# Hybrid attention and S5 block on eight cores: squares, root, S5 read order, last rows and block rate changed in stage 2

### What does this kernel compute?

```python
h = rmsnorm(x, g_norm) * (1 + scale) + shift            # x: (4, 8192, 1024)
q, k, v, f, z_a, u, z_b, g_a, g_b = split(h @ w_in)
y_a = forgetting_attention(q, k, v, log_sigmoid(f + b_f))   # 8 heads of 64, causal
y_a = y_a * silu(z_a)
y_b = gelu(s5_ssm(u, ...))                                  # 32 groups of 16 channels
y_b = y_b * sigmoid(y_b @ w_glu + b_glu) * silu(z_b)
merged = sigmoid(g_a) * (y_a @ w_up_a) + sigmoid(g_b) * (y_b @ w_up_b)
x = x + gate * (merged @ w_out)
out = x * rsqrt(mean(x * x, -1) + 1e-6) * g_final
```

### What was edited?

1. The rate at which block matmuls are planned into slots goes from 0.36 to 0.42; a matmul costs 0.22 of credit.
2. The squares of rows that are complete before attention ends are done on VectorE; the later ones stay on ScalarE.
3. The root on ScalarE and the reciprocal on VectorE go; GpSimd makes mean plus epsilon, and raises it to the power -0.5.
4. The S5 output is no longer copied into natural order (`natural`); the GLU product reads it as it lies, and the last multiplication of `zb` reads one operand with a stride and writes natural order.
5. In the last block each row tile gets its root, its scaling and its store by itself.

```diff
+RATE_5, RATE_B = 0.22, 0.42
-DVE_OPS = {..., "nat": 4, ..., "fin": 5}
+DVE_OPS = {..., "fin": 1, "sq": 1}
...
     def rate(s, kind):
-        return (0.22 if kind in ("S", "W", "Y") else 0.36) if s <= W.NSLOT else 0.95
+        return (RATE_5 if kind in ("S", "W", "Y") else RATE_B) if s <= W.NSLOT else 0.95
...
         elif kind == "glu" and key[2] == 0:
-            ready = max(ready, due["nat", key[1]] + 2)
+            ready = max(ready, W.end["za", key[1], 3] + 1)
...
-            if kind == "za" and key[2] == 2:
-                due["nat", key[1]] = e
-                dve.append((e, 4, ("nat", key[1])))
...
             if key[3] == 1:
-                act.append((e + 2, 2, ("sq", key[1], key[2])))
-                if key[2] == 3:
-                    act.append((e + 3, 3, ("rt", key[1])))
-                    dve.append((e + 4, 5, ("fin", key[1])))
+                if e < W.NSLOT - 3:
+                    W.sq_dve.add(key[1:3])
+                    dve.append((e + 1, 4, ("sq", key[1], key[2])))
+                else:
+                    act.append((e + 2, 2, ("sq", key[1], key[2])))
+                if key[1] == NCH - 1:
+                    dve.append((e + 4, 5, ("fin", key[1], key[2])))
+                elif key[2] == 3:
+                    for t in range(4):
+                        dve.append((e + 4, 5, ("fin", key[1], t)))
...
+            def root(b, t=None):                                   # GpSimd
+                ...
+                pool.tensor_scalar(out=rstd[b % 2][:, cols], in0=ss2[b % 2][:, cols], scalar1=1.0 / D, scalar2=EPS, op0=ALU.mult, op1=ALU.add).then_inc(s_ms, 1)
+                pool.wait_ge(s_ms, n + 1)
+                pool.tensor_tensor(out=rstd[b % 2][:, cols], in0=rstd[b % 2][:, cols], in1=mhalf[:, cols], op=ALU.pow).then_inc(s_rs, 1)
...
                 if b >= 1:
+                    root(b - 1)
                     for t in range(4):
-                        pool.wait_ge(s_dve, dn["fin", b - 1] - 3 + t)
+                        pool.wait_ge(s_dve, dn["fin", b - 1, t])
...
-                    pool.wait_ge(s_dve, dn["nat", b])
+                    pool.wait_ge(s_dve, dn["zb", b, 3])
                     yb_in(b + 1)
...
             for t in range(4):                                     # last block
-                pool.wait_ge(s_dve, dn["fin", b] - 3 + t)
+                root(b, t)
+                pool.wait_ge(s_dve, dn["fin", b, t])
...
-                            pe.wait_ge(s_dve, dn["nat", b])
+                            pe.wait_ge(s_yb, 64 * (b + 1))
-                        wt, y = {"glu": (wgl, ybN), "ua": (wua, yag), "ub": (wub, ybg)}[kind]
+                        wt, y = {"glu": (wgl, ybP), "ua": (wua, yag), "ub": (wub, ybg)}[kind]
...
-                if kind == "rt":                                   # ScalarE
-                    ...
-                    return act.activation(out=rstd[b % 2][:], in_=ss2[b % 2][:], func=AF.Sqrt, scale=1.0 / D, bias=K.cst[:, 0:1])
...
-            def natural(b):
-                ...
-                for fc in range(4):
-                    v.inc(dve.tensor_copy(out=ybN[:, fc, :].rearrange("p (n j) -> p j n", j=8), in_=ybP[:, fc]))
...
-                v.inc(dve.tensor_tensor(out=ybg[:, fc, :], in0=tmp[fc % 2][:], in1=tmp[2 + fc % 2][:], op=ALU.mult))
+                v.inc(dve.tensor_tensor(out=ybg[:, fc, :].rearrange("p (n j) -> p n j", j=8), in0=tmp[fc % 2][:].rearrange("p (n j) -> p n j", j=8),
+                                        in1=tmp[2 + fc % 2][:].rearrange("p (j n) -> p n j", j=8), op=ALU.mult))
...
+            def square(b, t):                                      # VectorE
+                ...
+                v.inc(dve.scalar_tensor_tensor(out=junk[:], in0=xj[t][:], scalar=1.0, in1=xj[t][:], op0=ALU.mult, op1=ALU.mult,
+                                               accum_out=ss2[b % 2][:, t:t + 1]))
...
-                v.inc(dve.reciprocal(out=rstd[b % 2][:], in_=rstd[b % 2][:]))
```

More of the change, by code:

```diff
@@ L1111, in attn_tiles @@
     return tiles
-DVE_OPS = {"h": 2, "T": 1, "t1": 1, "t2": 1, "x": 4, "arg": 4, "yo": 1, "nat": 4, "za": 2, "zb": 3, "ua": 1, "ub": 2, "o": 1, "fin": 5}
+DVE_OPS = {"h": 2, "T": 1, "t1": 1, "t2": 1, "x": 4, "arg": 4, "yo": 1, "za": 2, "zb": 3, "ua": 1, "ub": 2, "o": 1, "fin": 1, "sq": 1}
 def plan():
@@ L1150, in plan @@
     W.before = {}
-    W.mm_at = []
+    W.sq_dve = set()
     slot, credit = 4, 0.0
@@ L1296, in stage2 @@
         yaT = sb("z_yaT", [128, 4, 512], BF16)
-        ybP = sb("z_ybP", [128, 4, 8, 64], BF16)
-        ybN = sb("z_ybN", [128, 4, 512], BF16)
+        ybP = sb("z_ybP", [128, 4, 512], BF16)
         yag = sb("z_yag", [128, 4, 512], BF16)
@@ L1309, in stage2 @@
         rstd = [sb(f"z_rstd{i}", [128, 4]) for i in range(2)]
-        yo = [sb(f"q_y{i}", [128, 512], BF16) for i in range(2)]
+        mhalf = sb("z_mhalf", [128, 4])
+        yo = [junk[:, 0:512], junk[:, 512:1024]]
         h1 = hTb[1][:].rearrange("p k n -> p (k n)")
@@ L1343, in stage2 @@
         s_bgl = K.sem("z_bgl")
+        s_ms = K.sem("z_mean")
+        s_rs = K.sem("z_rstd")
+        s_mh = K.sem("z_mhalf")
         s_gf = K.sem("z_gfin")
@@ L1420, in yb_in @@
                 for fc in range(4):
-                    pool.dma_start(out=ybP[:, fc], in_=K.y_d[:, fc * 128:(fc + 1) * 128, (NCH - 1 - b) * 64:(NCH - b) * 64].rearrange("j p n -> p j n")
+                    pool.dma_start(out=ybP[:, fc].rearrange("p (j n) -> p j n", j=8), in_=K.y_d[:, fc * 128:(fc + 1) * 128, (NCH - 1 - b) * 64:(NCH - b) * 64].rearrange("j p n -> p j n")
                                    ).then_inc(s_yb, 16)
+            def root(b, t=None):
+                cols = slice(0, 4) if t is None else slice(t, t + 1)
+                for i in (range(4) if t is None else (t,)):
+                    if (b, i) in W.sq_dve:
+                        pool.wait_ge(s_dve, dn["sq", b, i])
+                    else:
+                        pool.wait_ge(s_act, an["sq", b, i])
+                if b >= 2:
+                    pool.wait_ge(s_dve, dn["fin", b - 2, 3])
+                n = b + (t or 0)
+                pool.tensor_scalar(out=rstd[b % 2][:, cols], in0=ss2[b % 2][:, cols], scalar1=1.0 / D, scalar2=EPS, op0=ALU.mult, op1=ALU.add).then_inc(s_ms, 1)
+                pool.wait_ge(s_ms, n + 1)
+                pool.tensor_tensor(out=rstd[b % 2][:, cols], in0=rstd[b % 2][:, cols], in1=mhalf[:, cols], op=ALU.pow).then_inc(s_rs, 1)
+            pool.memset(mhalf[:], -0.5).then_inc(s_mh, 1)
+            pool.wait_ge(s_mh, 1)
             pool.dma_start(out=bgl[:], in_=K.bglu_col).then_inc(s_c, 16)
@@ L1437, in pool_prog @@
                 pool.wait_ge(s_dve, dn["yo", g - 2])
-                pool.dma_start(out=K.y_d[:, (g - 2) * 16:(g - 1) * 16, :], in_=yo[g % 2][:]).then_inc(s_y5[g % 2], 16)
+                pool.dma_start(out=K.y_d[:, (g - 2) * 16:(g - 1) * 16, :], in_=yo[g % 2]).then_inc(s_y5[g % 2], 16)
             for i in range(2):
@@ L1641, in step @@
                         act.wait_ge(s_act, an["sq", b - (t == 0), (t + 3) % 4])
+                    elif W.sq_dve:
+                        act.wait_ge(s_dve, max(dn[("sq",) + k] for k in W.sq_dve))
                     return act.activation(out=junk[:], in_=xj[t][:], func=AF.Square, accum_out=ss2[b % 2][:, t:t + 1])
-                if kind == "rt":
[L1644 to L1647, removed]
-                    return act.activation(out=rstd[b % 2][:], in_=ss2[b % 2][:], func=AF.Sqrt, scale=1.0 / D, bias=K.cst[:, 0:1])
                 _, b, fc = key
@@ L1745, in s5_out @@
                 settled(0)
-                v.inc(dve.scalar_tensor_tensor(out=yo[g % 2][:].rearrange("p (n e) -> p e n", e=2), in0=th5.rearrange("p (e n) -> p e n", e=2),
+                v.inc(dve.scalar_tensor_tensor(out=yo[g % 2].rearrange("p (n e) -> p e n", e=2), in0=th5.rearrange("p (e n) -> p e n", e=2),
                                                scalar=1.0, in1=xs[g % 2].rearrange("p (e n) -> p e n", e=2), op0=ALU.add, op1=ALU.mult))
-            def natural(b):
-                dve.wait_ge(s_yb, 64 * (b + 1))
-                settled(0)
-                for fc in range(4):
-                    v.inc(dve.tensor_copy(out=ybN[:, fc, :].rearrange("p (n j) -> p j n", j=8), in_=ybP[:, fc]))
             def za(b, fc):
@@ L1772, in zb @@
                 dve.wait_ge(s_act, an["glu", b, fc])
+                if fc == 0:
+                    dve.wait_ge(s_yb, 64 * (b + 1))
                 settled(1)
-                v.inc(dve.scalar_tensor_tensor(out=tmp[2 + fc % 2][:], in0=thb[2 + fc % 2][:], scalar=1.0, in1=ybN[:, fc, :],
+                v.inc(dve.scalar_tensor_tensor(out=tmp[2 + fc % 2][:], in0=thb[2 + fc % 2][:], scalar=1.0, in1=ybP[:, fc, :],
                                                op0=ALU.add, op1=ALU.mult))
                 settled(0)
-                v.inc(dve.tensor_tensor(out=ybg[:, fc, :], in0=tmp[fc % 2][:], in1=tmp[2 + fc % 2][:], op=ALU.mult))
```

(28 more changed lines are left out.)

### What does the profiler show before the change?

One profiled execution on the slowest core, in us unless ns is written; L12 is line 12 of the kernel. 1 busy time (PEld: TensorE's weight loads), 2 busy tenths in 40 slices (PEclk: granted clock), 3 DMA queues, 4 the chain that ended last, 5 costly groups with the idle time before them and its releaser, 6 DMA issues.

```text
span 2211.0 us, 50519 instructions; the slowest of 8 cores (2147.0 to 2211.0 us)
## 1 busy us (share of the span) xinstructions
PE 2029.0 (92%) x17458; PEld 1088.8 (49%) x17458; DVE 1052.3 (48%) x1889; ACT 1525.6 (69%) x1977; POOL 370.7 (17%) x455
## 2 busy tenths in 40 slices
PE   5899998888889989899999899989999899999997
PEld 1455444443445555555555555555565454444442
DVE  5476777677646666563113211222123236446443
ACT  2455554566589999899999999998999853133231
POOL 2234334333123323221000100001000101011000
PEclk9899999999989999999999999999999899888887
DMA  9966696455758798655232424226232613031120
GB/s 245 205 177 183 181 279 196 116 181 158 205 159 212 194 208 211 186 157 150 69 94 75 124 72 134 77 78 180 76 92 81 188 59 93 22 115 56 60 76 39
DMA packets 157972, 301.93 MB, mean 137 GB/s; under 512 B 24744, under 2 KB 90696, under 8 KB 154504
## 3 DMA queue, kind: packets, MB, share of 16 engines
q0 software_dynamic: 52512, 156.43, 25.4%
q1 hardware_dynamic: 104352, 140.12, 22.6%
q10 hardware_dynamic: 864, 2.15, 0.3%
HBM read 227.12 MB, written 85.20 MB: 141 GB/s over the span
## 4 chain that ended last, share of the span: by engine, by line
PE 59%; ACT 6%; DMA 3%; issue 3%; DVE 1%; SPq 0%; POOL 0%; DVEq 0%; ACTq 0%; POOLq 0%
PE a_S L1488 20%; PE a_O L1511 9%; PE z_pf L1611 9%; PE a_S L1611 5%; ACT a_pT L1676 4%; PE z_pf L1597 3%; DMA a_V<-V_d 3%; PE z_pf L1582 3%; PE a_O L1611 2%; PE a_S L1597 2%; PE a_S L1582 2%; PE a_O L1597 1%; PE a_O L1582 1%; PE z_pf L1541 1%; PE a_S L1492 1%
## 5 line engine op out<-in xcount | busy, mean ns | idle before, releaser
L1676 ACT ACTIVATE a_pT<-a_S 128x1024 bf16<-128x1024 f32 x1056 | 1036.7, 1025 | 65.5 <-PE a_O L1511 22.3
L1488 PE MATMUL a_S<-a_Q,a_K 70*128 70x512 bf16 (+3 forms) x2304 | 648.5, 366 | 80.8 <-ACT a_pT L1676 41.3
L1511 PEld LDWEIGHTS a_O<-a_V,a_pT 128*128 128x128 bf16 x8448 | 398.0, 98 | 227.1 <-issue 16.1
L1511 PE MATMUL a_O<-a_V,a_pT 128*128 128x65 bf16 x8448 | 435.4, 194 | 0.2 <-ACT a_pT L1676 0.2
L1488 PEld LDWEIGHTS a_S<-a_Q,a_K 70*128 70x128 bf16 x2304 | 192.5, 98 | 289.8 <-issue 204.4
L1449 POOL DMA_DIRECT2D out<-z_x x28 | 15.0, 536 | 873.4 <-DVE z_x L1808 872.5
L659 PE MATMUL p_pf<-p_hT,wu 128*128 128x512 bf16 x512 | 127.6, 406 | 27.0 <-DVE p_Q L818 13.9
L1785 DVE SCALAR_TENSOR_TENSOR z_t<-z_th,z_pf 128x512 f32<-128x512 bf16 x70 | 48.1, 687 | 186.2 <-PE z_pf L1597 185.6
L482 POOL TENSOR_SCALAR p_hn<-p_x,p_rstd 128x1024 bf16<-128x1024 f32 x32 | 102.8, 3213 | 195.0 <-DVE p_rstd L834 194.6
L1693 DVE RECIPROCAL a_rec<-a_O 128x4 f32<-128x4 f32 x64 | 11.8, 185 | 244.5 <-PE a_O L1511 244.5
L633 PE MATMUL p_pf<-wv,p_hT 128*128 128x512 bf16 x512 | 123.6, 385 | 4.6 <-DVE p_V L817 2.4
(11 more groups left out here) (338 smaller groups left out, 3109.3 us busy)
## 6 DMA issues: line engine op xcount, KB each, us to landing
a_K<-K_d SPq DMA_DIRECT2D x288, 140.0 KB
a_V<-V_d SPq DMA_DIRECT2D x288, 130.0 KB
p_x<-x POOLq DMA_DIRECT2D x56, 512.0 KB, 6.4
z_x<-x POOLq DMA_DIRECT2D x32, 512.0 KB, 10.7
out<-z_x POOLq DMA_DIRECT2D x32, 512.0 KB, 3.7
M_d<-s_M SPq DMA_DIRECT2D x32, 320.0 KB, 4.3
z_mg<-M_d POOLq DMA_DIRECT2D x32, 320.0 KB, 4.5
V_d<-p_V POOLq DMA_DIRECT2D x16, 520.0 KB, 8.2
```

The lines of the kernel that those rows point to most:

```text
L1488: mm = pe.matmul(S[a % 2][:, c0:c0 + nq * 128], lhsT=k_t[:, k0:k0 + 128], rhs=q_t[:, i0 * 128:(i0 + nq) * 128], start=(j == 0), stop=(not ...
L1511: mm = pe.matmul(o3[:, i0 + t, :], lhsT=pT[a % 3][:, c0:c0 + 128], rhs=v_t[:, kt - 8 * c, :], start=new, stop=ends)
L1676: act.activation(out=pT[a % 3][:], in_=S[a % 2][:], func=AF.Exp).then_inc(s_exp, 1)
```

### What were the times without the change?

| what | value |
|---|---|
| time, median of 3 | 2162.4 us (2157.33 to 2287.36) |
| the profiled execution | span 2211.0 us on its slowest core (core 5); cores 2147.0 to 2211.0 us |
| die 0, die 1 (median of cores) | 2156.7 us at clock 0.970; 2199.2 us at clock 0.940 |
| PE busy | 2029.0 us, 92% |
| ACT busy | 1525.6 us, 69% |
| DVE busy | 1052.3 us, 48% |
| POOL busy | 370.7 us, 17% |

### What happened to the run time?

The kernel now needs 2.3% less time.

The changed kernel takes 2115.3 us (median of 5), the kernel before 2166.5 us. The ratio is 0.977, with a 95% interval of 0.9747 to 0.9793: 2.3% faster.

The account below looks back on a forecast made before the run. TensorE and ScalarE were taken as level beside attention, TensorE alone as bounding the tail. -38 + 19 - 22 - 4 = -45 us, less a few for waits that merely move, gave 2120 us, range 2098 to 2148.

Parts of the forecast that it names:

- The rate: Block matmuls beside attention: about 175 leave the tail, 38 us at full clock; longer slots give back 13 to 25, taken as 19.
- The terms stand side by side and are added up: Whole kernel: the separate gains and costs simply sum, -38 + 19 - 22 - 4 = -45 us.
- The roots: Block roots on ScalarE: table loads block the exponentials, 7 to 9 us each, three times within attention; 22 us come back.
- The copies leave VectorE, which is half idle: S5 output copies on VectorE: removing them was forecast to gain nothing.
- ScalarE also loses squares: Slots in attention: ScalarE losing squares and tables was a reason to take 19 us from 13 to 25; no separate price.
- The end: After the last row sum: one scaling and two small GpSimd operations remain of the old chain, 4 us less.
- The bad case, 2172 us: TensorE already sets every slot, the moved 38 us return whole, clock drops stay, VectorE's squares hold up heads: 2172 us.

### Why the sum came out right and two of its terms did not

The main cause: the higher rate moves 193 block matmuls from the tail into attention, which takes 40 us off the tail (361.7 to 321.7 us). Attention does not grow by them (1174.1 to 1166.6 us), because the stalls at its block boundaries were taken out at the same time: the places where one block ends with its root and the next begins with its copy. Neither gives the whole alone. With the rate alone the kernel took 0.998 of its time before; with all the rest and the old rate 0.990; with both 0.977.

- *The rate: 38 us off the tail, 19 us back in attention.* The size is right for the changed kernel, in part by luck. Against the same kernel at rate 0.36, the tail is 41.7 us shorter and attention 17.5 us longer. The plan moves 193 matmuls, not 175, and TensorE at full clock makes one in 0.21 us. The steady slots (one exponential each) went from 94 to 91 in 100 us, because nearly every slot now carries two matmuls and takes 1.11 us. At 0.36 about a third carries one; with ScalarE's 0.98 us for those and 1.11 us for the others the mean comes to 1.063 us, an estimate that fits the 94. But this costs more than was forecast: the first 650 slots with block matmuls take 27 us longer, 0.04 us each, at the upper end of the forecast 0.02 to 0.04. The last 50 give 10 us back (72.8 to 62.7 us), which no term held: TensorE waits near the end of attention for rows of V, 8.8 to 12.1 us at the old rate and 0.7 to 4.0 us at the new one.
- *The terms stand side by side and are added up.* This step failed. It makes the rate worth 19 us by itself, and it was worth nothing: on the kernel before, rate 0.42 cut the tail by 37 us and lengthened attention by 36 us. The steady slots cost the same as in the changed kernel, 91 in 100 us in both; the rest of the loss lay in the stretches with a copy or a root, which ran 82 and 80 slots in 100 us where the changed kernel runs 90. The old form of the kernel needs 25 us more of attention than the new one at 0.36, and 43 us more at 0.42. Most of the difference is one boundary. At 0.36 the third lies in the last slots of attention, where the new form takes as long as the old (126.7 and 126.2 us for the last 100 slots), so the stall at it costs nothing; at 0.42 it lies ahead of them and costs 17 us (129.4 against 112.4 us for 100 slots). The first copy adds 4 us (3.5 us at 0.36, 7.5 us at 0.42): TensorE waited 1.5 to 2.7 us there at 0.36 and 4.1 to 9.4 us at 0.42 (cores 0 to 3). The first two boundaries together cost no more at 0.42 than at 0.36, 18 and 21.5 us. At 0.42 the parts do add: roots 18, squares 9.5, copy 12, of 43.
- *The roots: 22 us, as three in attention at 7 to 9 us each.* The sum is about right, the split is not: with the roots of the first seven blocks back on ScalarE the kernel took 1.008 of its changed time. The three in attention cost 17.9 us, 6.0 each, and the tail, which the term left out, grew by 3.4 us. Two table loads and the root hold ScalarE for 2.9 us. At the first one TensorE waits 3.15 us and then works for about 5 us at 1.2 GHz, the lower of its clock levels (granted clock 0.53 over these 5 us; two matmuls in 1.01 to 1.06 us, then in 0.60). The Trainium skill, "ScalarE: Activation LUTs", section "What ACT_TABLE_LOAD costs", gives 1283 ns for a load, as the trace does, and a drain of about 1380 ns with each switch, 2.66 us in all. The drain is not in these rows: load, root, load and the next exponential follow each other within 0.03 us, and the rows decide here.
- *The copies leave VectorE, which is half idle: nothing.* This step failed. With the copy put back, and with it the order and the fetch that belong to it, attention was 11.9 us longer and the kernel took 2125.1 us. An engine that works in a fixed order is not free because it is half idle: VectorE stood 8.1 us for the first S5 rows, then copied for 4.7 us, and TensorE waited 6.5 us for the product behind it and came back at the lower clock (two matmuls in 1.01 us). That place makes 6.5 us of the 11.9; another 6.2 us lie at the third boundary, and whether the copy or the moved fetch causes them is not shown. In the changed kernel TensorE takes the S5 rows itself, and the trace of the slowest core shows no wait of it for them.
- *ScalarE also loses squares*, which was left inside the 19 us without a price. Put back on ScalarE, the twelve squares cost 9.5 us of attention, 0.8 us each; the time rose by some 10 us, with 5 to 6 us of uncertainty on each of the two times. ScalarE is about 95% busy in attention (47 to 48 us in 50), which leaves little room for pieces of 1.2 us.
- *The end: 4 us less.* It was 3 us: from the last square to the end of the span 12.6 us before, 9.6 us after. GpSimd issues the store of the row before (0.60 us) and then needs 0.18 + 0.56 us for the root of the last row.
- *The bad case, 2172 us*: TensorE sets every slot, so the moved matmuls come back whole. The kernel before with the new rate came close to it, at 0.998 of its time, with 37 us off the tail and 36 us back in attention, but not because TensorE sets every slot: the steady slots took back only a part, the stalls at the first copy and the third boundary the rest. That it did not happen to the changed kernel rests on the stalls that went.

The sum was -45 us and the likeliest time 2120 us; the stages give -47.5 us and the time is 2115.3 us. That they agree so well is luck in part. Taken in the order in which the terms were priced, all the rest at the old rate gave 23 us and then the rate 24 us, where 26 and 19 had been forecast; taken the other way round, the rate alone gave nothing and the rest 47 us. The copy and the squares, at about 20 us without a term of their own, are part of what lets the rate gain, and the forecast did not see that the gain hangs on them. Open is why the second boundary costs the old form more at rate 0.36 than at 0.42 (13.6 and 7.4 us), and the first less (7.9 and 11.0 us).

### What carries over to other kernels?

When filler work is spread over slots at a fixed rate, price the rate together with the holes in the slots: here the same rate was worth 0 us with the holes and 24 us without. Ask also where the new rate puts each hole: the same block boundary cost nothing in the last slots of attention, where TensorE stood for other reasons, and 17 us ahead of them. A table load or an ordered copy costs the wait of the engine behind it, plus the time that engine then spends at its lower clock, and not its own length: a root that held ScalarE for 2.9 us cost 6.0 us. An engine at half load is free only where its order lets it be; look for the row in which it stands waiting ahead of work that others need.

### What did the runs show of the hardware?

- The copy of 128x512 bf16 that writes every eighth element took 1.53 us, and the four of a block, which overlap, 4.70 us. Multiplications that read and write in order took 0.69 us for as many elements; no run here copies in order. The new last multiplication, which reads one float32 operand with a stride of 64 elements and writes in order, takes 1.05 us. So the order moved from a slow write into a less slow read: 4.70 us a block became about 4 x 0.36 = 1.4 us (an estimate, 1.05 - 0.69 for each multiplication). The Trainium skill, "SBUF — State Buffer", section "Door 1: The DMA port swizzle", speaks of 16-byte lines and a penalty for each access that goes on to a new one. Both strides here do that with every element (16 and 256 bytes), and both forms took longer than a multiplication in order, by 0.84 and 0.36 us.
- GpSimd's power of -0.5 takes 1.05 us for 128x4 and 0.56 us for 128x1, with 0.18 us for the mean.
- A square with a row sum over 128x1024 takes VectorE 1.23 us and 0.08 us to read the sum, ScalarE 1.06 and 0.19 us.
